# Two layers of a transformer block meet: norms run on the whole token range, or on each stream beside the other's products

## What was changed

`down2_0` is cut in three: four groups at the full width, then the last four for the context alone (`down2_0_ctx`) and again for the latent stream (`down2_0_lat`), whose weights are read twice. Key and value of layer 1 are likewise done first for the context (`k_1_ctx`, `v_1_ctx`), ahead of `glu_1`, and later for the latent stream. The function `bridge` puts the pieces of a stream's post norm, residual, pre norm and modulation between the slabs: the context's beside `down2_0_lat`, the latent's beside `k_1_ctx` and `v_1_ctx`. The slabs of modulation `2_1_0` move ahead of `up2_0`, in place of the filler matmuls. The convolution's norm moves from the ends of the first two gate products to after single groups (`conv_norm`); its taps in layer 1 move from key and value to p, q and the gates. GpSimd sums squares in two running sums, not in one.

```diff
@@ plan
+        if l == 1:
+            plan += [Linear(f"{k}_1_ctx", 8, [8], S, "scalar", source=f"{k}_1", first=S) for k in ("k", "v")]
-        plan += [Linear(f"{k}_{l}", 8, [8], S if l == 0 else TOK, "scalar") for k in ("k", "v")]
+        plan += [Linear(f"{k}_{l}", 8, [8], S, "scalar") for k in ("k", "v")]
...
-        plan += [Linear(f"up2_{l}", 2 * FC, [8], n, ("scalar", "vector")),
-                 Linear(f"down2_{l}", 8, DOWN, n, "scalar")]
         if l == 0:
             modulation(2, 1, 0)
+        plan += [Linear(f"up2_{l}", 2 * FC, [8], n, ("scalar", "vector"))]
+        if l == 0:
+            plan += [Linear("down2_0", 4, DOWN, n, "scalar")]
+            plan += [Linear(f"down2_0_{k}", 4, DOWN, S, "scalar", source="down2_0", first=first, skip=4)
+                     for k, first in (("ctx", S), ("lat", 0))]
+        else:
+            plan += [Linear("down2_1", 8, DOWN, n, "scalar")]
...
-        TAP_SHARE = [{"p": 6, "q": 6, "k": 0, "v": 0, "gate": 6}, {"p": 0, "q": 3, "k": 6, "v": 5, "gate": 1}]
+        TAP_SHARE = [{"p": 6, "q": 6, "gate": 6}, {"p": 6, "q": 4, "gate": 4}]
+        CONV_DONE = [7, 15]
@@ tensor
+            def bridge(i, first):
+
+                if i == 1:
+                    stat(lambda c: O[:, c, first:first + S], 2, S, presum, 2)
+                elif i == 10:
+                    stat(lambda c: SC[:, c, 0:S], 2, S, presum, 3)
...
-                if l == 1:
-                    stat(lambda c: QK[:, 8 + c, :], KC, TOK, sq_ready, 3)
-                    mod_rows("2_1_0", range(12, 16))
-                    mod_turn("2_1_0")
-                    stored()
...
+                if l == 0:
+                    mod_rows("2_1_0", range(3))
...
                 stat(lambda c: QK[:, 8, 0:w], 1, w, presum, 3)
...
+                if l == 0:
+                    mod_rows("2_1_0", range(3, 10))
...
                 stat(lambda c: QK[:, 8 + c, 0:w], KC, w, sq_ready, 3)
                 if l == 0:
-                    keep_busy(BUSY[w][2])
+                    mod_rows("2_1_0", range(10, 16))
...
                 linear(f"down2_{l}", of_f(w), arriving=(hid_ready, n["hid"]))
                 n["hid"] += FC
                 if l == 0:
-                    for k in range(3):
-                        mod_slab("2_1_0", k)
-                stat(lambda c: O[:, 0, 0:w], 1, w, presum, 3)
-                if l == 0:
-                    for k in range(3, 12):
-                        mod_slab("2_1_0", k)
+                    stored()
+                    linear("down2_0_ctx", of_f(S, S))
+                    linear("down2_0_lat", of_f(S), between=lambda i: bridge(i, S))
+                    linear("k_1_ctx", of_h(S, S), arriving=coming(), between=lambda i: bridge(i, 0))
+                    values_by_token("v_1_ctx", VALUES2, lambda g: bridge(8 + g, 0))
+            stat(lambda c: O[:, 0, 0:S], 1, S, presum, 3)
@@ scalar
+            def bridge(i, s):
+
+                if i == 2:
+                    root(2, S, 1.0 / D, 1, first=s * S)
+                elif i == 11:
+                    root(3, S, 1.0 / D, 1, first=s * S)
+                elif i >= 12:
+                    for c in range(2 * i - 24, 2 * i - 22):
+                        modulated(1, 3, c, s)
+                    if i > 12:
+                        for c in range(2 * i - 26, 2 * i - 24):
+                            high_modulated(c, s)
@@ vector
+            def bridge(i, s):
+
+                if i in (2, 11):
+                    inverse(S, first=s * S)
+                elif 3 <= i < 9:
+                    first = (4 * i - 11) // 3
+                    post_norm(0, 3, HS, range(first, (4 * i - 7) // 3), s)
+                elif i == 9 and s == 0:
+                    prepare(1)
+                elif i in (12, 13):
+                    dve.wait_ge(x_ready, n["x"])
+                    for c in range(4 * i - 48, 4 * i - 44):
+                        scaled(c, s)
+                elif i > 13:
+                    for c in range(2 * i - 28, 2 * i - 26):
+                        low_modulated(c, s)
...
+                def conv_norm(g):
+
+                    step = g - CONV_DONE[l]
+                    if step <= 0:
+                        taps(TAP_SHARE[l]["gate"])
+                    if step == 0:
+                        assert not todo
+                    elif step == 2:
+                        dve.wait_ge(conv_ready, 4 * (l + 1))
+                        centre(CV, 4, w, 1.0 / 512)
+                    elif step == 5:
+                        inverse(w)
+                    elif step == 6:
+                        normed(CV, 4, w)
@@ gpsimd
+                    main, ctx, lat = (LIN["down2_0" + k].empty0["scalar"] for k in ("", "_ctx", "_lat"))
+                    for c in range(2, 4):
+                        pool.wait_ge(emptied["scalar"], main + c + 1)
+                        own.inc(g.tensor_tensor(O[:, c % 2, :], O[:, c % 2, :], O[:, c, :], ALU.add))
+                    for first, s in ((ctx, 1), (lat, 0)):
+                        cols = slice(s * S, s * S + S)
+                        for c in range(4, KC):
+                            pool.wait_ge(emptied["scalar"], first + c - 3)
+                            own.wait(own.n)
+                            ins = g.tensor_tensor(O[:, c % 2, cols], O[:, c % 2, cols], O[:, c, cols], ALU.add)
+                            if c < KC - 2:
+                                own.inc(ins)
+                            else:
+                                ins.then_inc(presum, 1)
+                        square_rows(cols, X_READS + KC * (3 - s - 1))
```

More of the change, by code:

```diff
@@ L78, with __init__ @@
 class Linear:
-    def __init__(self, name, groups, tiles, n, emptied, kind="features", halved=True, source=None, first=0):
+    def __init__(self, name, groups, tiles, n, emptied, kind="features", halved=True, source=None, first=0, skip=0):
         self.name, self.groups, self.tiles, self.n, self.kind, self.halved = name, groups, tiles, n, kind, halved
@@ L84, in __init__ @@
         self.per = len(tiles)
-        self.source, self.first = source or name, first
+        self.source, self.first, self.skip = source or name, first, skip
         self.step = 8 if name.startswith("branch") else RING if self.per == 1 else 2
@@ L371, in later, with turns @@
                 return At(N, k // N.per, k // N.per, None), k % N.per
-        def turns(eng, L, body, ahead=None):
+        def turns(eng, L, body, ahead=None, between=None):
             def group(at):
@@ L378, in group @@
                         ahead(at.later(j + AHEAD_SLABS))
+                        if between is not None:
+                            between(at.g * L.per + j)
                 if body is not None:
@@ L471, in build @@
         TAPS = [(k, c) for k in range(1, CONV_TAPS) for c in range(4)]
-        TAP_SHARE = [{"p": 6, "q": 6, "k": 0, "v": 0, "gate": 6}, {"p": 0, "q": 3, "k": 6, "v": 5, "gate": 1}]
-        for share in TAP_SHARE:
-            assert 4 * share["p"] + 8 * (sum(share.values()) - share["p"]) >= len(TAPS)
+        TAP_SHARE = [{"p": 6, "q": 6, "gate": 6}, {"p": 6, "q": 4, "gate": 4}]
+        CONV_DONE = [7, 15]
+        for share, last in zip(TAP_SHARE, CONV_DONE):
+            assert 4 * share["p"] + 8 * share["q"] + (last + 1) * share["gate"] >= len(TAPS)
         block = ctx.enter_context(nc.Block())
@@ L508, in _, with linear @@
             n = Tally()
-            def linear(name, rhs, waits=(), extra=None, arriving=None):
+            def linear(name, rhs, waits=(), extra=None, arriving=None, between=None):
                 L = LIN[name]
@@ L562, in group @@
                                 tile(one, 0, kc, kc)
+                        if between is not None:
+                            between(1)
                         return
@@ L814, in _ @@
                                 lambda g: rope(QK[:, 8 + g, 0:S], (emptied["scalar"], ek + g + 1)))
[L815 to L820, removed]
+                for i in range(3):
+                    linear(f"gate_{l}_{i}", of_h(w), extra=lambda g: conv_norm(8 * i + g, l, w))
                 n["pool"] += 4
@@ L910, in one, with values_by_token @@
                         after(at.g)
-                products(name, one)
-            def values_by_token(name, spaces, beside=None):
+                products(name, one, between)
+            def values_by_token(name, spaces, beside=None, between=None):
                 L = LIN[name]
@@ L1021, in gain, with plain, one @@
                                      bias=vcol(vl, V1["ln_b"] + 8 * ln + c)).then_inc(x_ready, 1)
+            def plain(name, y, sq, between=None):
+                L = LIN[name]
+                cols = slice(L.first, L.first + L.n)
+                def one(at):
+                    act.wait_ge(slab_done, at.full())
+                    src, c = bank[at.u % 2][:, 0:L.n], at.g + L.skip
+                    nc.scalar.copy(y[:, c, cols], src)
```

(150 more changed lines are left out.)

108 lines of the change are left out of this document (49 added, 59 removed).

## What the kernel has to compute

```python
for l in range(2):
    mod, modc = silu(c) @ w_mod[l] + b_mod[l], silu(c_ctx) @ w_mod[l] + b_mod[l]
    sh1, sc1, gt1, sh2, sc2, gt2 = split(mod)          # csh1.. from modc
    h  = rms_norm(xl, g_pre_mix[l]) * (1 + sc1) + sh1
    hc = rms_norm(xc, g_pre_mix[l]) * (1 + csc1) + csh1
    # glu, q, k, v, p, gates from h; in layer 1 only k and v are taken from hc
    y, yc = token_mixer(h, hc, ...)
    xl = xl + gt1 * rms_norm(y, g_post_mix[l])
    xl = xl + gt2 * rms_norm(swiglu(rms_norm(xl, g_pre_ffn[l]) * (1 + sc2) + sh2), g_post_ffn[l])
    if l == 0:
        ...  # the same two lines for xc
return xl
```

## The kernel as it stood

| | before |
|---|---|
| median of three runs | 2801.36 us (2800.45 to 2804.05) |
| profiled execution | 2800.08 us, span 2798.3 us |
| TensorE busy | 2618.7 us, 94% |
| VectorE busy | 1590.7 us, 57% |
| ScalarE busy | 1168.5 us, 42% |
| GpSimd busy | 184.2 us, 7% |
| chain that ended last | TensorE 82%, VectorE 10%, ScalarE 3%, DMA 3% |
| halving a slab, low half, VectorE (516) | mean 1167 ns |

### Profiler output for the unedited kernel

One profiled execution on the slowest core, in us unless ns is written; L12 is line 12 of the kernel. 1 busy time (PEld: TensorE's weight loads), 2 busy tenths in 40 slices (PEclk: granted clock), 3 DMA queues, 4 the chain that ended last, 5 costly groups with the idle time before them and its releaser, 6 DMA issues.

```text
span 2798.3 us, 40694 instructions
## 1 busy us (share of the span) xinstructions
PE 2618.7 (94%) x15666; PEld 2118.0 (76%) x15666; DVE 1590.7 (57%) x2578; ACT 1168.5 (42%) x2057; POOL 184.2 (7%) x193
## 2 busy tenths in 40 slices
PE   5989999999988999899999999999997999997997
PEld 3855778888657999888885557788884989675997
DVE  2376465552477885568836864533324775674554
ACT  2345354432456664523335422432222524633543
POOL 3000100001000000341000001000000300000000
PEclk8999999999999999999999999999998999998999
DMA  7257222223255456323324422122235424445454
GB/s 256 91 193 277 96 75 97 96 87 96 84 173 181 145 176 183 125 97 120 106 91 156 131 86 84 60 97 97 87 99 176 151 91 142 153 131 211 165 173 143
DMA packets 111052, 369.31 MB, mean 132 GB/s; under 512 B 12800, under 2 KB 14848, under 8 KB 110784
## 3 DMA queue, kind: packets, MB, share of 16 engines
q1 hardware_dynamic: 108896, 360.25, 38.7%
q0 software_dynamic: 2016, 7.12, 0.8%
HBM read 366.27 MB, written 1.05 MB: 131 GB/s over the span
## 4 chain that ended last, share of the span: by engine, by line
PE 82%; DVE 10%; ACT 3%; DMA 3%; issue 1%; POOL 1%; SPq 0%; POOLq 0%; DVEq 0%; ACTq 0%
PE bank L539 22%; PE bank L541 22%; PE bank L540 22%; PE bank L543 3%; PE bank L659 2%; PE bank L680 2%; DMA ring<-in_w_mod 2%; DVE conv_space L1733 2%; PE bank L586 2%; PE bank L610 2%; PE bank L669 2%; DVE w_low L1350 2%; DVE rstd L1445 1%; DVE smax L1503 1%; PE bank L619 1%
## 5 line engine op out<-in xcount | busy, mean ns | idle before, releaser
L539 PE MATMUL bank<-h_high,w_high 128*128 128x512 f32 (+1 forms) x2848 | 978.7, 344 | 55.4 <-DVE w_low L1350 30.5
L1350 DVE TENSOR_TENSOR w_low<-ring,w_high 128x1024 fp32r<-128x1024 f32 (+2 forms) x516 | 601.4, 1167 | 647.3 <-ACT w_high L890 646.5
L540 PE MATMUL bank<-h_low,w_high 128*128 128x512 f32 (+1 forms) x2848 | 964.3, 339 | 0.0
L541 PE MATMUL bank<-h_high,w_low 128*128 128x512 f32 (+1 forms) x2848 | 964.1, 339 | 0.0
L539 PEld LDWEIGHTS bank<-h_high,w_high 128*128 128x128 f32 x2848 | 548.1, 192 | 124.4 <-issue 39.1
L890 ACT CAST w_high<-ring 128x1024 fp32r<-128x1024 f32 (+2 forms) x516 | 505.2, 981 | 272.3 <-DMA ring<-in_w_down 161.3
L541 PEld LDWEIGHTS bank<-h_high,w_low 128*128 128x128 f32 x2848 | 547.8, 192 | 56.4
L540 PEld LDWEIGHTS bank<-h_low,w_high 128*128 128x128 f32 x2848 | 548.1, 192 | 56.0 <-issue 0.7
L539 PE MATMUL bank<-f_high,w_high 128*128 128x256 f32 (+1 forms) x704 | 237.0, 337 | 1.2 <-DVE w_low L1350 1.1
L540 PE MATMUL bank<-f_low,w_high 128*128 128x256 f32 (+1 forms) x704 | 236.5, 336 | 0.0
L541 PE MATMUL bank<-f_high,w_low 128*128 128x256 f32 (+1 forms) x704 | 236.5, 336 | 0.0
(11 more groups left out here) (194 smaller groups left out, 2722.2 us busy)
## 6 DMA issues: line engine op xcount, KB each, us to landing
ring<-in_w_mod SPq DMA_DIRECT2D x192, 512.0 KB, 4.2
ring<-in_w_up SPq DMA_DIRECT2D x176, 512.0 KB, 3.2
ring<-in_w_down SPq DMA_DIRECT2D x64, 384.0 KB, 3.1
ring<-in_w_gate SPq DMA_DIRECT2D x48, 512.0 KB, 3.2
ring<-in_w_down SPq DMA_DIRECT2D x64, 320.0 KB, 3.0
ring<-in_w_k SPq DMA_DIRECT2D x24, 512.0 KB, 3.2
ring<-in_w_v SPq DMA_DIRECT2D x24, 512.0 KB, 3.2
ring<-in_w_mix SPq DMA_DIRECT2D x16, 512.0 KB, 4.0
```

The source lines that it names most:

```text
L539: pe.matmul(out, wh[:, cols], high, start=first, stop=False)
L540: pe.matmul(out, wh[:, cols], low, start=False, stop=False)
L541: ins = pe.matmul(out, wl[:, cols], high, start=False, stop=last)
L1350: v.tensor_tensor(wl[:, cols], raw[:, cols], wh[:, cols].bitcast(F32), ALU.subtract).then_inc(low_ready, 1)
```

## Expected

TensorE was taken to bound the kernel, busy 94% of the span. The terms -46.5 + 9 + 4 + 6 + 7 - 2 = -22.5 us turn 2801.4 into 2779 us, range 2767 to 2790.

## On the chip

About level: a run takes 0.38% less time than it did.

| | before | after |
|---|---|---|
| median, same chip in turn | 2801.8 us (2798.8 to 2804.1, 9 runs) | 2790.9 us (2787.7 to 2796.6, 9 runs) |
| ratio | | 0.9962, 95% interval 0.9953 to 0.9971 |
| span of the profiled execution | 2798.3 us | 2789.1 us |
| TensorE busy | 2618.7 us | 2609.0 us |
| VectorE busy | 1590.7 us | 1634.1 us |

The kernel became 11 us faster; 22 were forecast. The page of the changed kernel, TensorE and its clock by slices of 70 us: the 31st slice, where the layers met, is at 8 and no longer 7; the 26th, where the slabs of modulation now stand, is at 8 where it was 9.

What follows compares the result with a forecast made beforehand.

Steps and rivals of the forecast that it cites:

- the size of the meeting: Between down2_0 and glu_1: 46.5 us go to two norms in a row, which the change hides, so -46.5 us.
- the convolution's norm: Moved off the ends of its groups, it gives back 2 us.
- the price of the split: Down, key and value groups in two passes of 256 tokens: 0.014 us per matmul, 648 matmuls, 9 us added.
- The four split statistics: The norms' statistics, split by stream, stay on TensorE and add about 4 us.
- the modulation slabs: Moved into the gap ahead of up2_0: 5 us come back, plus 1 us allowed for a lower clock.
- as an estimate 7 us of new waits: VectorE's filter taps beside narrow p and q groups, and norm pieces beside narrow slabs, add 7 us.
- the strongest way to a slower kernel: Narrow down groups: pieces lag, four statistics each wait 8 us, taps stall p and q by 10; 2806 us; slower 0.02.

## Review

### Why the prediction was right on the way and wrong on the size

**The cause.** The kernel became 11 us faster (2801.8 to 2790.9) because the two norms between the layers no longer stand alone: the meeting and its small waits took 47.1 us of TensorE's time in the trace before, and are gone. Of that, 29.5 us are lost again in the same stretch: 10.8 for the split, 3.4 for statistics, 15.3 of new waits. Another 6.4 are lost ahead of `up2_0`, where the slabs of modulation now stand. That the hiding is what gains is shown by taking it away for one stream: with the context's norms behind the down slabs the kernel took 2804.2 us, 13.3 more, and the whole gain was gone.

**Right: the size of the meeting.** The forecast took the two norms on the whole width at 46.5 us, plus 2 for the convolution's norm; the trace gives 47.1 for both together.

**Nearly right: the price of the split.** Two passes of 256 columns for one of 512 were forecast to cost 9 us, from 0.014 us a matmul; the products take 10.8 us more. Without the norms beside them narrow down matmuls do run at the forecast pace: 63.2 us for 528, against 59.8 for the 264 wide ones that they replace, 3.4 us more. The other 2 us in the down groups came with the waits. The four split statistics took 3.4 us where 4 were forecast.

**Right, with one part unseen: the modulation slabs.** Forecast were 6 us for their place ahead of `up2_0`, and the stretch grew by 6.4. With the slabs left out altogether, and filler matmuls in their place as before, the stretch took 8.0 us less, 1.6 less than in the kernel before: the post norm's alternating order had won that at the same spot. The reciprocal and the first wide matmul are 7.6 us apart without the slabs and 11.8 with them.

**Wrong: "as an estimate 7 us of new waits".** This is the step that failed; 15.3 us were measured: 5.3 in the narrow down groups, 4.1 at the context's first key matmul, 4.3 in `q_1` and 1.6 in two more. The 7 us were set without a row, and they left out an engine. Two things make most of the waits:

- GpSimd. The change gives it the squares of the context's second norm, which ScalarE made before, and they run while VectorE does its pieces; the forecast did not count them. With six of the eight squares and the additions that sum them left out, all 5.3 us of waits in the narrow down groups went, these groups took 65.0 us instead of 72.1, and the kernel 2780.9 us, 10 less. GpSimd's sums came late (2.9 us of the waits) and its work slowed VectorE: a multiplication of 256 columns took 0.83 us beside it and 0.42 without. The Trainium skill says why in "SBUF — State Buffer", section "Who interferes with whom": a VectorE instruction with two inputs in SBUF contends with a GpSimd instruction that reads SBUF. The traces agree: both inputs of these multiplications and of the low halves lie there, and the low half of a 640 column slab went from 0.82 to 1.23 us. ScalarE was busy 8.1 of 22 us in that stretch; giving the squares back to it was not tried.
- The taps of the convolution's filter. The forecast named up to six of them beside a narrow p group and four beside q, but had only the one unsourced figure for them and the norm pieces together. VectorE was busy 29.0 of 29.0 us beside q, and TensorE waited 4.3 us for low halves in `q_1` and then ran some matmuls at the lower clock. With the taps spread over key and value too, those waits went, the stretch up to the last gate took 5.4 us less and the kernel 2782.7 us.

The first matmul of the context's keys waits 4.1 us for the norm's output. With two more groups of `down2_0` cut in two, so eight more slabs ahead of it, the wait was still 2.9 us, but for weights; the kernel took 2790.0 us, no gain that can be told from none. So more slabs don't help, and this wait has two causes one behind the other.

What the forecast called the strongest way to a slower kernel did happen, on a smaller scale: it had each of the four statistics wait 8 us and p and q stall by 10; the statistics waited 3.1 us in all and `q_1` 4.3. Its sum is also off: the forecast without the 7 us (-29.5), plus 32 and 10, gives 2814 us and not 2806.

**Not forecast: 4.9 us lost and 3.0 us won elsewhere.** The stages behind the layer's gates took 379.8 us instead of 374.9. Of that, the meeting ahead of `up2_1` took 34.8 instead of 32.3 us; in kernels with the same code there it was 33.0 to 34.8, so much of it is chance. Not all of the 4.9 is: these stages took 377.5 to 380.6 us in the six profiled kernels with the changed code there, and 374.9 and 375.0 in the two without. Which part of the change costs this was not isolated. The 3.0 us won ahead of `out_0` can't be told from chance as a whole, since `out_0` starts at 1685.1 to 1691.4 us in six kernels with the same code up to there. One stage in it is shorter each time, that of the first keys and values of the block (60.7 us instead of 63.9), where GpSimd now keeps two running sums. Put alone into the kernel before, these shortened the stage to 59.1 us in the trace, but the kernel's ratio of 0.9997 (0.9987 to 1.0007) shows no gain that can be told from none.

Put together from the forecast of -22.5: waits +8.3, split +1.8, later stages +4.9, earlier stages -3.0, and 1.2 for the rest (meeting +1.4, slabs +0.4, statistics -0.6). That gives -9.3, where the profiled spans differ by -9.2; the medians differ by -10.9.

### What to carry to other kernels

Work hidden beside a stream of products costs nothing only while each slab's own preparation stays on time, so add up every engine per slab, and count GpSimd's work against VectorE's, since here it made VectorE's multiplications take up to twice as long. A chain of norms that took 26.4 us with nothing beside it still cost 13.2 us when hidden, with GpSimd's squares beside it, and about 6 without most of them. The same squares beside the longer slabs of key and value (24 matmuls, not 15 or 18) made TensorE wait only 0.2 us, which speaks for the slab's length as the other half of the cause; that was not tested by itself. A split by token costs little in matmuls (3.4 us for 528) but about halves the time per slab in which weights are halved and everything else is done.

### What the runs showed of the hardware that was not expected

- VectorE and GpSimd: 0.83 against 0.42 us for the same multiplication of 256 columns, 1.23 against 0.82 for a low half of 640 columns. GpSimd is slowed as well: its squares of the context's 256 columns took 0.61 to 1.26 us in the changed kernel, and 0.61 to 0.79 where no weights were halved beside them.
- A wait costs more than its length. TensorE's clock fell to its lower level (1.2 GHz) after some of the waits: behind the 4.1 us wait at `k_1_ctx` 17 matmuls ran 0.21 us apart where 0.12 is usual, 1.6 us more; the windows of these stages show a clock of 0.94.

```profile
2145.00:2173.00 28.00, 24.75 (x191) 24.67 (x192) 19.45 (x26) 14.61 (x25) 7.06 (x6) 0.94 0.46 147
```

- With the context's norms moved behind them, the narrow down groups ran 461 matmuls in 55 us with no wait, at 182 GB/s, so neither the DMA nor the halving is at its limit at that pace.

```profile
2075.00:2130.00 55.00, 55.00 (x461) 55.00 (x460) 24.85 (x28) 26.23 (x42) 2.97 (x5) 1.00 0.65 182
```
